# Causal mask of two attention layers: from products on TensorE to the maximum pass on VectorE

## The chip, the cores and the metric

One core of a Trainium2 chip runs the kernel. The core has a matrix engine (TensorE, PE in the profile; its weight loads are listed as PEld), a vector engine (VectorE, DVE), a scalar engine (ScalarE, ACT), a general engine (GpSimd, POOL) and a queue engine (SyncE, SP) that issues the transfers. SBUF is the working memory, PSUM the memory of eight banks into which TensorE writes. The metric is the device time of one execution in microseconds.

## The reference

A decoder trunk of two layers over 512 tokens, width 1024, 16 heads of 64, in float32. Layer 0 mixes tokens by sparse attention with three branches (compressed blocks, selected blocks, window), weighted by gates for each head. At this size selected blocks and window both cover all earlier tokens, so each of these branches is causal softmax attention. Layer 1 is attention with forget gates. Each layer is followed by a gated MLP with a short causal convolution, and each sublayer by a layer norm. What matters here is the masked softmax:

```
def masked_softmax(s, mask):
    s = jnp.where(mask, s, -jnp.inf)
    m = jnp.max(s, axis=-1, keepdims=True)
    m = jnp.where(jnp.isfinite(m), m, 0.0)
    e = jnp.exp(s - m)
    d = jnp.sum(e, axis=-1, keepdims=True)
    return e / jnp.where(d > 0, d, 1.0)
...
# layer 0, window branch (selected branch alike), one chunk of queries
s_w = jnp.einsum('bgrqd,bgkd->bgrqk', qr, k_band) * scale
p_w = masked_softmax(s_w, win_mask)
o_w = jnp.einsum('bgrqk,bgkd->bgrqd', p_w, v_band)
# layer 1, one block of 128 queries
logits = einsum('bhqd,bhkd->bhqk', q[:, :, s0:s1], k[:, :, :s1]) * scale
logits = logits + cum[:, :, s0:s1, None] - cum[:, :, None, :s1]
p = masked_softmax(logits, arange(s0, s1)[:, None] >= arange(s1)[None, :])
```

## The kernel before

Attention is cut into units. A unit is one head, one branch and one tile of 128 queries; query tile i (0 to 3) sees (i+1) x 128 keys, so a unit's scores are 128 rows by 128, 256, 384 or 512 columns, and only the last 128 columns hold masked places. The sparse layer has 128 units (u = 0 to 127), 32 for each group of four heads; the forgetting layer has 64 (u = 128 to 191), 8 for each pair of heads.

The steps of a unit u, each on one engine:

1. TensorE, scores (`nsa_scores`, `fox_scores`): two products into PSUM bank 2 or 3 (by u's parity), split in a high and a low part for precision, then a third, the mask (`mask`, line 1041): a bf16 identity times a bf16 triangle of 0 and -1e30, added into the last 128 columns. The mask product signals `s_sc`. Before it writes, the unit waits until the exponential of unit u-2 has read the same bank (`s_ex`).
2. VectorE, `unit_max` (line 1454): a reduction over the scores in PSUM into `negmax`, the negated maximum.
3. ScalarE, `unit_exp` (line 679): exp(score - maximum) from PSUM into the SBUF tile `prob` (three buffers, u mod 3), and the row sums. It waits for the maximum, and from the fourth unit on for the transposes of unit u-3, which read the same buffer of `prob`.
4. VectorE takes the reciprocal of the row sums (line 1460). In the sparse layer POOL scales the probabilities with it and the gate (line 523); in the forgetting layer VectorE scales them (line 1467).
5. TensorE transposes `prob` in blocks of 128 (`turn`, line 1089) into PSUM; ScalarE copies the high part (`unit_hi`, line 686), VectorE subtracts it for the low part (`unit_lo`, line 1471).
6. TensorE multiplies pairs of units with the values (`pv`, lines 1102 to 1105).

Every engine runs its instructions in the order in which they are written; waits are on semaphores. The order is written by hand: in iteration u TensorE issues the scores of unit u+2, then a slice of a weight product (`kstep`, lines 927 to 929: the projections of the next group or pair), the value products of an earlier pair of units, and the transposes of unit u. VectorE does the maximum of u+2, the reciprocal (and scaling) of u+1 and the low part of u-1, with the steps of the compressed branch, the rotations and the head sums in between. In the last sparse group and the last forgetting pair there are no `kstep` slices left; a few products of the output projection take some of their places. Weights come by SP's queue in chunks of 512 KB into four buffers; ScalarE copies a chunk's high part (line 585) and POOL subtracts it (line 466, in parts on line 514 in the sparse loop).

The constants are loaded at the start: an identity, the 128 x 128 triangle `causal`, and a mask for the compressed branch. VectorE makes bf16 copies of the first two (`identb`, `causalb`), and TensorE waits for them (`s_cst` at 4) before the attention. `work` is a scratch area of five tiles of 512 columns; the fifth, `swapped`, later takes the exchanged halves for the rotations, which SP moves (`swap_halves`).

Of the kernel before, what the change touches and what calls it, by code (L numbers as in the profile page):

```python
# [25 lines left out]
BF16 = mybir.dt.bfloat16  # L26
ALU = mybir.AluOpType
ACT = mybir.ActivationFunctionType
AX = mybir.AxisListType

P = 128
D, SEQ, DEPTH = 1024, 512, 2
# [16 lines left out]
NEG = -1e30  # L49
# [24 lines left out]
def build_trunk(nc, t, out):  # L74
    with ExitStack() as ctx:
        def sb(name, shape, dt=F32):
            return ctx.enter_context(nc.sbuf_tensor(name, shape, dt))
# [10 lines left out]
        ident = sb("ident", [P, P])  # L88
        identb = sb("identb", [P, P], BF16)
        causal = sb("causal", [P, P])  # L90
        causalb = sb("causalb", [P, P], BF16)
        cmask = sb("cmask", [P, QT, 2, CS])
# [13 lines left out]
        negmax = sb("negmax", [P, 4])  # L106
        psumrow = sb("psumrow", [P, 4])
# [10 lines left out]
        ps = ctx.enter_context(nc.psum_tensor("ps", [P, 8, 512], F32))  # L118
# [41 lines left out]
        qs, ks, kw, vv, qf = ([nsa[2 + n], nsa[7 + n]] for n in range(5))  # L160
# [127 lines left out]
        def _(sp):  # L288
            small = [
                (ident[:, :], t["c_ident"]), (causal[:, :], t["c_causal"]), (cmask[:, :, :, :], t["c_cmask"]),  # L290
            ]
# [35 lines left out]
            def swap_halves(n):  # L327

                rn, k = n - (n + 2) // 4, n % 4
                src = tmpf if k == 0 else qf[n // 4 % 2][:, k - 2, :]  # L330
                q = HD // 2
                sp.wait_ge(s_pf, n + 1)
                if rn:

                    sp.wait_ge(s_r2, rn)
                for b in range(4):
                    sp.dma_start(swapped[b * q:(b + 1) * q, :], src[(b ^ 1) * q:((b ^ 1) + 1) * q, :]).then_inc(s_sr, 16)
# [232 lines left out]
        def _(act):  # L570
# [102 lines left out]
            def unit_exp(u, i):  # L673

                act.wait_ge(s_nm, u + 1)
                if u >= 3:
                    act.wait_ge(s_pt, u - 2)
                n, b = (i + 1) * P, u % 4
                nc.scalar.activation(prob[:, u % 3, 0:n], ps[:, BS + u % 2, 0:n], ACT.Exp,  # L679
                                     bias=negmax[:, b:b + 1], accum_out=psumrow[:, b:b + 1]).then_inc(s_ex, 1)  # L680

# [243 lines left out]
        def _(pe):  # L925
# [113 lines left out]

            def mask(bank, i, stop=True):  # L1040
                return nc.tensor.matmul(ps[:, bank, i * P:(i + 1) * P], identb[:, :], causalb[:, :], start=False, stop=stop)  # L1041

            def nsa_scores(u):
                g, v = u // 32, u % 32
                h, i, br = v // 8, v % 4, v % 8 // 4
                par = g % 2
                if v % 8 == 0:

                    pe.wait_ge(s_pl, 4 * g + 3 + h // 2)
                    if h == 0:  # L1050
                        pe.wait_ge(s_sw[par], 32 * (g // 2 + 1))
                if u >= 2:
                    pe.wait_ge(s_ex, u - 1)
                n, b = (i + 1) * P, BS + u % 2
                for part in range(2):
                    nc.tensor.matmul(ps[:, b, 0:n], qs[par][:, h, i * P:n], (ks, kw)[br][par][:, part, 0:n], start=part == 0, stop=False)  # L1056
                mask(b, i).then_inc(s_sc, 1)

# [71 lines left out]

            pe.wait_ge(s_cst, 4)
            pe.wait_ge(s_cmpr, 1)
# [170 lines left out]
            def fox_scores(u, v, par, pair, rows_landed):  # L1303

                h, i = v // 4, v % 4
                if v == 0:
                    pe.wait_ge(s_pl, NSA_ITEMS + 3 * pair + 2)
                    pe.wait_ge(s_bl[par], rows_landed)
                if v == 4:
                    pe.wait_ge(s_plb, pair + 1)  # L1310
                pe.wait_ge(s_ex, u - 1)
                n, b = (i + 1) * P, BS + v % 2
                nc.tensor.matmul(ps[:, b, 0:n], fqs[par][:, h, i * P:n], fkd[par][:, h, 0, 0:n], start=True, stop=False)
                nc.tensor.matmul(ps[:, b, 0:n], fqb[par][:, h, i * P:n], fkd[par][:, h, 1, 0:n], start=False, stop=False)
                mask(b, i).then_inc(s_sc, 1)

# [67 lines left out]
        def _(dve):  # L1384
# [6 lines left out]
            dve.wait_ge(s_ld[0], 16)  # L1391
            nc.vector.tensor_copy(identb[:, :], ident[:, :]).then_inc(s_cst, 1)
            for k in range(KB):
# [28 lines left out]
            for n in range(2):  # L1422
                dve.wait_ge(s_ld[1 + n], 16)
            nc.vector.tensor_copy(causalb[:, :], causal[:, :]).then_inc(s_cst, 1)
            cmp_blocks(1)
# [26 lines left out]
            def unit_max(u, i):  # L1452
                dve.wait_ge(s_sc, u + 1)
                nc.vector.tensor_reduce(negmax[:, u % 4:u % 4 + 1], ps[:, BS + u % 2, 0:(i + 1) * P], AX.X, ALU.max, negate=True).then_inc(s_nm, 1)  # L1454

# [298 lines left out]
def shape_constants():  # L1754

    import numpy as np
    f = np.float32
# [8 lines left out]
    return {  # L1766
        "c_ident": np.eye(P, dtype=f), "c_causal": np.where(k <= q, 0.0, NEG).astype(f),
        "c_cmask": np.ascontiguousarray(np.stack([seen, seen], axis=2)),
# [21 lines left out]
```

## Time and profile before

| | |
|---|---|
| median of 3 runs | 1435.7 us (1435.67 to 1437.13) |
| the profiled execution | 1436.59 us, span 1434.8 us |
| busy: PE, DVE, ACT, POOL | 1365.8, 695.5, 671.3, 625.2 us |
| sparse units | about 92 to 366 us of the span |
| forgetting units | about 812 to 1017 us of the span |

The profile is one execution, taken by the hardware profiler. A matmul's end is modelled and consecutive matmuls overlap, so the time that one costs TensorE is read from the start of one to the start of the next, or from the chain of waits, where each piece holds only its own share. The chain is followed back from the last instruction: at each step to what released it, or to the instruction before it on its engine. An engine that idles off this chain costs nothing.

### The profile page before, as it was taken

How to read it: one execution, taken by the hardware profiler on the slowest of the kernel's cores; microseconds unless marked ns; L12 is line 12 of the kernel's file. 1: busy time of each engine (PE TensorE's matmuls, PEld its weight loads, DVE VectorE, ACT ScalarE, POOL GpSimd, SP SyncE). 2: the span in 40 equal slices, each digit the busy share in tenths (PEclk: the TensorE clock that was granted, in tenths of full speed). 3: DMA queues.
4: the chain of work that ended last, by engine and by line, in shares of the span. 5: the costliest groups of instructions: out<-in, count | busy, mean ns of one | idle time of the engine just before them, and what ended most of it. 6: DMA issues, size and time to landing. Idle time of an engine off the chain costs nothing.

```text
span 1434.8 us, 20012 instructions
## 1 busy us (share of the span) xinstructions
PE 1365.8 (95%) x7050; PEld 1120.4 (78%) x7050; DVE 695.5 (48%) x1312; ACT 671.3 (47%) x1249; POOL 625.2 (44%) x406
## 2 busy tenths in 40 slices
PE   8979999988999999999999999999999999999997
PEld 6857777767788888888888787887788888888886
DVE  3346776767374344341008577778384434342006
ACT  4346767666334444443113567677334444443110
POOL 2366767674335444444444222323334444444441
PEclk9999999999999999999999999999999999999999
DMA  9432221211423333334222322121423333334221
GB/s 285 96 74 53 45 52 45 54 43 30 148 59 103 102 102 88 102 97 135 91 89 75 95 68 69 46 76 60 167 68 91 100 101 91 100 93 142 88 74 58
DMA packets 170237, 127.59 MB, mean 89 GB/s; under 512 B 24032, under 2 KB 155860, under 8 KB 170164
## 3 DMA queue, kind: packets, MB, share of 16 engines
q1 hardware_dynamic: 170164, 126.63, 30.1%
q8 instruction: 44, 0.72, 0.2%
q14 instruction: 29, 0.24, 0.1%
HBM read 116.98 MB, written 4.39 MB: 85 GB/s over the span
## 4 chain that ended last, share of the span: by engine, by line
PE 76%; DVE 14%; issue 3%; ACT 2%; POOL 2%; DMA 1%; SPq 1%; DVEq 0%; POOLq 0%; ACTq 0%
PE ps L927 15%; PE ps L929 14%; PE ps L928 14%; PE ps L1189 6%; PE ps L1191 6%; PE ps L1188 6%; PE ps L1089 3%; PE ps L1103 2%; DVE xt L1611 2%; DVE ptl L1471 2%; DVE prob L1467 1%; DVE negmax L1454 1%; PE ps L1056 1%; DVE xt L1601 1%; DVE stats L1605 1%
## 5 line engine op out<-in xcount | busy, mean ns | idle before, releaser
L466 POOL TENSOR_TENSOR wl<-raw,wh 128x1024 fp32r<-128x1024 f32 x178 | 432.4, 2432 | 668.7 <-ACT wh L585 668.5
L927 PE MATMUL ps<-xh,wh 128*128 128x512 f32 x968 | 391.8, 405 | 0.0
L929 PE MATMUL ps<-xh,wl 128*128 128x512 f32 x968 | 379.0, 392 | 0.0
L928 PE MATMUL ps<-xl,wh 128*128 128x512 f32 x968 | 377.9, 390 | 0.0
L585 ACT ACTIVATE wh<-raw 128x1024 fp32r<-128x1024 f32 x192 | 201.8, 1052 | 199.9 <-PE ps L1191 190.9
L929 PEld LDWEIGHTS ps<-xh,wl 128*128 128x128 f32 x968 | 182.1, 188 | 39.0
L927 PEld LDWEIGHTS ps<-xh,wh 128*128 128x128 f32 x968 | 184.1, 190 | 32.7 <-issue 0.2
L928 PEld LDWEIGHTS ps<-xl,wh 128*128 128x128 f32 x968 | 182.9, 189 | 32.3
L1632 DVE SCALAR_TENSOR_TENSOR work<-ps,conv,work 128x511 f32<-128x511 f32 x88 | 66.0, 750 | 221.2 <-ACT work L807 155.9
L679 ACT ACTIVATE prob<-ps,negmax 128x128 f32<-128x128 f32 x192 | 101.0, 526 | 84.6 <-DVE negmax L1454 82.5
L1189 PE MATMUL ps<-wl,gh 128*128 128x512 f32 x352 | 139.6, 396 | 0.0
L1188 PE MATMUL ps<-wh,gh 128*128 128x512 f32 x352 | 138.5, 394 | 0.0
L1601 DVE SCALAR_TENSOR_TENSOR xt<-xt,ps 128x512 f32<-128x512 f32 x32 | 20.5, 682 | 242.7 <-PE ps L1191 242.5
L1454 DVE TENSOR_REDUCE negmax<-ps 128x1 f32<-128x128 f32 x192 | 93.3, 487 | 85.0 <-PE ps L1041 82.9
L523 POOL TENSOR_SCALAR prob<-prob,rinv,gate 128x128 f32<-128x128 f32 (+3 forms) x128 | 87.3, 682 | 75.1 <-DVE rinv L1460 72.8
L1191 PE MATMUL ps<-wh,gl 128*128 128x512 f32 x352 | 110.7, 395 | 0.0
L686 ACT ACTIVATE pth<-ps 128x128 fp32r<-128x128 f32 x192 | 83.2, 433 | 54.0 <-PE ps L1089 52.6
L1089 PE MATMUL ps<-ident,prob 128*128 128x128 f32 x480 | 89.6, 285 | 17.8 <-DVE ptl L1471 9.8
L1471 DVE TENSOR_TENSOR ptl<-ps,pth 128x128 fp32r<-128x128 f32 x192 | 92.0, 480 | 2.8 <-ACT pth L686 1.8
L1089 PEld LDWEIGHTS ps<-ident,prob 128*128 128x128 f32 x480 | 56.8, 144 | 36.3 <-POOL prob L523 19.5
L810 ACT ACTIVATE gh<-work 128x512 f32 (+1 forms) x44 | 27.8, 632 | 119.2 <-DVE work L1644 119.2
L1188 PEld LDWEIGHTS ps<-wh,gh 128*128 128x128 f32 x352 | 66.1, 188 | 16.4
(198 smaller groups left out, 2084.7 us busy)
## 6 DMA issues: line engine op xcount, KB each, us to landing
raw<-in_ffn_w_up SPq DMA_DIRECT2D x88, 512.0 KB, 3.8
raw<-in_ffn_w_down SPq DMA_DIRECT2D x44, 512.0 KB, 3.5
raw<-in_fox_w_in SPq DMA_DIRECT2D x24, 512.0 KB, 4.1
raw<-in_nsa_w_in SPq DMA_DIRECT2D x12, 512.0 KB, 4.9
xt<-in_x SPq DMA_DIRECT2D x8, 512.0 KB, 5.0
raw<-in_nsa_w_in SPq DMA_DIRECT2D x16, 256.0 KB, 3.9
raw<-in_nsa_w_o SPq DMA_DIRECT2D x8, 512.0 KB, 3.9
raw<-in_fox_w_o SPq DMA_DIRECT2D x8, 512.0 KB, 3.5
```

What stands on the lines that cost most here:

```text
L466: nc.gpsimd.tensor_tensor(wl[:, slot, :, :], raw[:, slot, :, :], wh[:, slot, :, :].bitcast(F32), ALU.subtract).then_inc(s_wl, 1)
L585: nc.scalar.activation(wh[:, slot, :, :], raw[:, slot, :, :], ACT.Copy).then_inc(s_wh, 1)
L679: nc.scalar.activation(prob[:, u % 3, 0:n], ps[:, BS + u % 2, 0:n], ACT.Exp, bias=negmax[:, b:b + 1], accum_out=psumrow[:, b:b + 1]).then_ ...
L927: nc.tensor.matmul(o, ah, bh, start=start, stop=False)
L928: nc.tensor.matmul(o, ah, bl, start=False, stop=False)
L929: return nc.tensor.matmul(o, al, bh, start=False, stop=stop)
L1089: last = nc.tensor.transpose(ps[:, BT + u % 2, kt * P:(kt + 1) * P], prob[:, u % 3, kt * P:(kt + 1) * P], ident[:, :])
L1188: nc.tensor.matmul(ps[:, 2 * m + h, :], a_h, hi_w[:, cs], start=start, stop=False)
L1189: nc.tensor.matmul(ps[:, 2 * m + h, :], a_h, lo_w[:, cs], start=False, stop=False)
L1191: last = nc.tensor.matmul(ps[:, 2 * m + h, :], a_l, hi_w[:, h * 512:(h + 1) * 512], start=False, stop=stop)
L1454: nc.vector.tensor_reduce(negmax[:, u % 4:u % 4 + 1], ps[:, BS + u % 2, 0:(i + 1) * P], AX.X, ALU.max, negate=True).then_inc(s_nm, 1)
L1471: nc.vector.tensor_tensor(turned_blocks(ptl, i), ps[:, BT + u % 2, 0:(i + 1) * P].rearrange("p (k c) -> p k c", c=P), turned_blocks(pth, i ...
```

## The change

The mask products go, with the two bf16 constants. A bf16 row mask `seen` of 128 x 512 takes their place: 384 columns of zeros, then the triangle. Its last n columns are the mask of a unit with n columns. The constant is 128 x 512 float32 now, and loaded into the scratch tile `swapped`, from which VectorE converts it; SP's first exchange of halves waits for that conversion.

In place of the reduction VectorE runs one pass, `tensor_tensor_reduce`: out = (scores + mask) x -1, written to `prob` in SBUF, with the minimum of out as `negmax`. The exponential then works in place on `prob`, with scale -1. So the wait for `prob`'s earlier reader moves from ScalarE to VectorE, and TensorE's scores wait for the pass of unit u-2 (`s_nm`) instead of its exponential. The second score product signals `s_sc`.

```
@@ buffers @@
-        identb = sb("identb", [P, P], BF16)
-        causal = sb("causal", [P, P])
-        causalb = sb("causalb", [P, P], BF16)
+        seen = sb("seen", [P, SEQ], BF16)
@@ SP @@
-                (ident[:, :], t["c_ident"]), (causal[:, :], t["c_causal"]), (cmask[:, :, :, :], t["c_cmask"]),
+                (ident[:, :], t["c_ident"]), (swapped[:, :], t["c_causal"]), (cmask[:, :, :, :], t["c_cmask"]),
...
                 sp.wait_ge(s_pf, n + 1)
+                if not rn:
+                    sp.wait_ge(s_cst, 3)
@@ ScalarE, unit_exp @@
                 act.wait_ge(s_nm, u + 1)
-                if u >= 3:
-                    act.wait_ge(s_pt, u - 2)
                 n, b = (i + 1) * P, u % 4
-                nc.scalar.activation(prob[:, u % 3, 0:n], ps[:, BS + u % 2, 0:n], ACT.Exp,
-                                     bias=negmax[:, b:b + 1], accum_out=psumrow[:, b:b + 1]).then_inc(s_ex, 1)
+                nc.scalar.activation(prob[:, u % 3, 0:n], prob[:, u % 3, 0:n], ACT.Exp,
+                                     bias=negmax[:, b:b + 1], scale=-1.0, accum_out=psumrow[:, b:b + 1]).then_inc(s_ex, 1)
@@ TensorE @@
-            def mask(bank, i, stop=True):
-                return nc.tensor.matmul(ps[:, bank, i * P:(i + 1) * P], identb[:, :], causalb[:, :], start=False, stop=stop)
...
                 if u >= 2:
-                    pe.wait_ge(s_ex, u - 1)
+                    pe.wait_ge(s_nm, u - 1)
                 n, b = (i + 1) * P, BS + u % 2
                 for part in range(2):
-                    nc.tensor.matmul(ps[:, b, 0:n], qs[par][:, h, i * P:n], (ks, kw)[br][par][:, part, 0:n], start=part == 0, stop=False)
-                mask(b, i).then_inc(s_sc, 1)
+                    last = nc.tensor.matmul(ps[:, b, 0:n], qs[par][:, h, i * P:n], (ks, kw)[br][par][:, part, 0:n], start=part == 0, stop=part == 1)
+                last.then_inc(s_sc, 1)
...
-            pe.wait_ge(s_cst, 4)
...
-                pe.wait_ge(s_ex, u - 1)
+                pe.wait_ge(s_nm, u - 1)
...
-                nc.tensor.matmul(ps[:, b, 0:n], fqb[par][:, h, i * P:n], fkd[par][:, h, 1, 0:n], start=False, stop=False)
-                mask(b, i).then_inc(s_sc, 1)
+                nc.tensor.matmul(ps[:, b, 0:n], fqb[par][:, h, i * P:n], fkd[par][:, h, 1, 0:n], start=False, stop=True).then_inc(s_sc, 1)
@@ VectorE @@
-            nc.vector.tensor_copy(identb[:, :], ident[:, :]).then_inc(s_cst, 1)
...
-            nc.vector.tensor_copy(causalb[:, :], causal[:, :]).then_inc(s_cst, 1)
+            nc.vector.tensor_copy(seen[:, :], swapped).then_inc(s_cst, 1)
...
             def unit_max(u, i):
                 dve.wait_ge(s_sc, u + 1)
-                nc.vector.tensor_reduce(negmax[:, u % 4:u % 4 + 1], ps[:, BS + u % 2, 0:(i + 1) * P], AX.X, ALU.max, negate=True).then_inc(s_nm, 1)
+                if u >= 3:
+                    dve.wait_ge(s_pt, u - 2)
+                n = (i + 1) * P
+                nc.vector.tensor_tensor_reduce(out=prob[:, u % 3, 0:n], in0=ps[:, BS + u % 2, 0:n], in1=seen[:, SEQ - n:SEQ], scale=-1.0, scalar=3e38,
+                                               op0=ALU.add, op1=ALU.min, accum_out=negmax[:, u % 4:u % 4 + 1]).then_inc(s_nm, 1)
@@ constants @@
-        "c_causal": np.where(k <= q, 0.0, NEG).astype(f),
+        "c_causal": np.concatenate([np.zeros((P, SEQ - P), f), np.where(k <= q, 0.0, NEG).astype(f)], axis=1),
```

## Rows read from the trace of the kernel before

**Rows 1.** The profile's page: rate in 40 slices; the chain's shares by engine
```profile
GB/s 285 96 74 53 45 52 45 54 43 30 148 59 103 102 102 88 102 97 135 91 89 75 95 68 69 46 76 60 167 68 91 100 101 91 100 93 142 88 74 58
...
PE 76%; DVE 14%; issue 3%; ACT 2%; POOL 2%; DMA 1%; SPq 1%; DVEq 0%; POOLq 0%; ACTq 0%
```
**Rows 2.** Stretches: us; PE, PEld, DVE, ACT, POOL busy (count); granted clock, DMA share, GB/s
```profile
133.10:167.35 34.25, 32.01 (x204) 25.42 (x204) 24.34 (x65) 23.62 (x61) 22.88 (x27) 1.00 0.14 32
...
306.10:340.19 34.09, 26.29 (x162) 21.13 (x162) 22.74 (x64) 22.34 (x58) 20.23 (x25) 0.90 0.15 45
...
917.05:943.41 26.36, 25.51 (x144) 21.23 (x145) 20.59 (x42) 18.78 (x41) 7.17 (x3) 1.00 0.23 62
996.26:1017.00 20.74, 15.72 (x93) 11.52 (x94) 18.05 (x36) 12.33 (x28) 5.13 (x2) 1.00 0.23 76
```
**Rows 3.** Groups by form, PE, DVE, ACT: busy us, mean ns; idle before, releaser
```profile
L1041 PE MATMUL ps<-causalb,identb 128*128 128x128 bf16 x192 | 45.2, 235 | 0.0
...
L1454 DVE TENSOR_REDUCE negmax<-ps 128x1 f32<-128x512 f32 x48 | 32.8, 684 | 14.7 <-PE ps L1041 14.2
L1471 DVE TENSOR_TENSOR ptl<-ps,pth 128x512 fp32r<-128x512 f32 x48 | 32.6, 679 | 0.8 <-ACT pth L686 0.6
...
L1689 DVE TENSOR_TENSOR_SCAN fcum<-fone,fz 16x512 f32<-16x512 f32 x1 | 1.2, 1211 | 0.0
...
L679 ACT ACTIVATION_READ_ACCUMULATOR prob<-ps,negmax 128x1 f32 x192 | 37.1, 193 | 0.0
...
L686 ACT ACTIVATE pth<-ps 128x512 fp32r<-128x512 f32 x48 | 28.7, 597 | 16.2 <-PE ps L1089 15.5
...
L804 ACT ACTIVATE work<-work 128x512 f32<-128x512 f32 x44 | 27.8, 632 | 79.2 <-DVE work L1635 79.2
```
**Rows 4.** Chain in order of time (start us, us, what): mask products, first and last
```profile
95.39 0.13 PE ps L1041
...
204.48 0.07 PE ps L1041
204.56 0.29 PE ps L927
204.85 0.23 PE ps L928
...
987.73 0.07 PE ps L1041
```
**Rows 5.** The same chain: maxima, first and last, and a one-column instruction
```profile
93.64 0.21 DVE negmax L1454
...
99.74 0.08 DVE rinv L1460
...
1007.51 0.56 DVE negmax L1454
```
**Rows 6.** The same chain where the two loops begin
```profile
93.87 0.47 ACT prob L679 x2
...
94.38 1.01 PE ps L1056 x2
...
814.59 0.20 ACT prob L679
```
**Rows 7.** The same chain at the stop of a forgetting pair
```profile
967.39 1.83 DVE prob L1467
```
**Rows 8.** POOL in order of time at that stop: start us, us, instruction
```profile
966.75 2.39 POOL L466 TENSOR_TENSOR wl<-raw,wh 128x1024 fp32r<-128x1024 f32 x1 [7.33 <-ACT wh L585]
```
**Rows 9.** Line 1471's instructions: shortest, median, longest ns
```profile
L1471 DVE TENSOR_TENSOR ptl<-ps,pth x192: 271/481/693, 99.7 to 1015.5; 128x128 fp32r<-128x128 f32 x48, 128x256 fp32r<-128x256 f32 x48, 128x384 fp32r<-128x384 f32 x48, 128x512 fp32r<-128x512 f32 x48
```
**Rows 10.** DVE in order of time at the mask's conversion
```profile
45.60 0.16 DVE L1424 CAST causalb<-causal 128x128 bf16<-128x128 f32 x1
...
53.91 4.18 DVE L1408 TENSOR_TENSOR kp<-kc,pe 128x248 f32<-128x248 f32 x4 [5.80 <-ACT kc L615]
```
**Rows 11.** One stretch with the lower clock, columns as in rows 2
```profile
305.56:312.38 6.82, 6.28 (x27) 5.79 (x28) 3.42 (x11) 2.92 (x8) 3.22 (x4) 0.50 0.25 76
```

More of the change, by code:

```diff
@@ L1766, in shape_constants @@
     return {
-        "c_ident": np.eye(P, dtype=f), "c_causal": np.where(k <= q, 0.0, NEG).astype(f),
+        "c_ident": np.eye(P, dtype=f), "c_causal": np.concatenate([np.zeros((P, SEQ - P), f), np.where(k <= q, 0.0, NEG).astype(f)], axis=1),
         "c_cmask": np.ascontiguousarray(np.stack([seen, seen], axis=2)),
```

## The prediction

> **What bounds the kernel now.** I read the chain that ended last first: TensorE holds 76% of the span and VectorE 14% [rows 1], so a product that leaves TensorE is worth its streaming time wherever TensorE is on that chain, and nothing elsewhere. The busy times by stretch come next. The change lives in two loops: the 128 units of the sparse layer (92 to 366 us) and the 64 units of the forgetting layer (812 to 1017 us). In a normal stretch of the sparse loop TensorE is busy 32.0 of 34.25 us while VectorE has 24.3; without interleaved weight products (306 to 340 us) it falls to 26.3 of 34.1. A normal pair of forgetting heads has 25.5 of 26.36 us, and the last pair 15.7 of 20.7 with VectorE at 18.1 [rows 2]. So there are three regimes: TensorE nearly saturated, TensorE and VectorE taking turns, and VectorE alone. I then counted, in the chain itself, how often the two lines that the change touches stand on it: of the 192 mask products (L1041) 58 in the sparse loop and 37 in the forgetting loop (first and last in [rows 4]), and of the 192 maxima (L1454) 35 and 6, first and last in [rows 5].
>
> **What a mask product costs on TensorE.** It is listed at 235 ns [rows 3], but that is mostly pipeline. In the chain it holds 0.07 us, and the weight product behind it holds 0.29 instead of the 0.23 of the next one [rows 4], so it costs 0.07 + 0.06 = 0.13 us. Over all 192 that is 25 us, the gain if TensorE never waited. Only those on the chain count. Sparse loop: 58, of which I strike 10, about one in six, where TensorE would arrive at a scaled or transposed block before POOL or VectorE has it; 48 x 0.13 = 6.2 us. Forgetting loop: every normal pair has one stop, where a VectorE scaling of 128 columns takes 1.83 us [rows 7], beside POOL's 2.39 us subtraction of a weight chunk that starts 0.64 us before it and ends with it [rows 8]. The end of that subtraction is set by ScalarE's copy before it, so the three masks inside the stop are worth nothing and five of eight are; the 37 on the chain are these (six pairs of five, and seven in the first). 37 x 0.13 = 4.8 us. Together 11.0 us.
>
> **What the new pass costs on VectorE.** The maximum over 512 columns takes 684 ns, and a two-operand pass that reads PSUM and SBUF and writes SBUF takes 679 [rows 3]; the addition and the write are therefore free, and so is the second read (no SBUF-side conflict with POOL: that two-operand pass never took more than 693 ns in 192 executions [rows 9]). What the trace does not show is how this engine hands out an accumulated value. Bounds: 0, if the maximum leaves with the pass as it does in the reduction; 0.19 us, if a separate read-out is needed and nothing overlaps it, as ScalarE's is listed (193 ns [rows 3]); far above, a pass that carries a running value at the speed of the scan, 1211 ns against 684 [rows 3], or 0.53 us over 512 columns and 0.33 us over the mean of 320. I take 0.10 us: a read-out as a second small instruction, nearest to the 0.08 us that a one-column instruction adds on VectorE behind a maximum [rows 5], with a little for the later signal. On the chain that is 41 x 0.10 = 4.1 us. ScalarE shows such a read-out behind each exponential [rows 3]. The Trainium skill (VectorE: DVE Perf Modes, section "Two Vector instructions with no wait between them") says the same of VectorE: an operation that also writes out its accumulator is two instructions. By its Vector Engine (DVE) Microarchitecture Reference (section "Measured stream behaviour on trn2") an instruction has a fixed cost of about 75 ns; by that the term would be 3.1 us and the sum 1 us better, as an estimate.
>
> **The exponential** now reads SBUF. ScalarE's 512-column passes take 632 ns from SBUF and 597 from PSUM [rows 3]: 0.035 us each. Fifteen executions stand on the chain in the sparse loop: 0.5 us lost. In the forgetting loop it is covered by the stop of [rows 7].
>
> **The earlier release.** The scores of unit u+2 now wait for the maximum of unit u, not its exponential. In steady state neither wait binds. At the two loop entries it does: the exponential of the first unit holds 0.47 us and the scores start right behind it [rows 6]. Starting after the maximum saves 0.47 less the later maximum, 0.10, so some 0.35 at each entry: 0.7 us (at least 0, if the work behind waits for the exponential anyway; at most 0.9).
>
> **Edits at nothing.** The new wait of the maximum for the transposes of unit u-3 is met before it is asked: TensorE, in order, issues the transposes of u-3 ahead of the scores of u, for which the same instruction waits. Without that cover the low parts and scalings queued behind the maximum on VectorE would be late, and the transposes and value products that wait for them. The mask row is 256 KB instead of 64: at the first slice's 285 GB/s [rows 1] that is 0 to 0.7 us later for the loads behind it, the weights of later products; their cover is the products that TensorE already has in its queue, so I take 0. The wider conversion to bf16 replaces one at 45.60 us; four more short passes follow and then VectorE idles 5.80 us [rows 10], so some 0.3 us more is covered. SP's new wait for that conversion stands before its first exchange of halves, which follows a copy of a product that starts only after this idle time; the weight loads behind it on SP are not held. The conversion of the identity, now gone, ran while VectorE waited for the input.
>
> **Sum**, against the profiled execution's own 1436.59 us (span 1434.8): -11.0 + 4.1 + 0.5 - 0.7 = -7.1, so 1429.5. The median of the runs is 0.9 lower, so I predict 1428.6. With the read-out at 0 the gain is 11.2, at 0.19 it is 3.4; the likeliest case's own range is 1424 to 1433.
>
> **Rivals.** (1) VectorE takes the place of TensorE: with the read-out, or the signal after it, at 0.2 to 0.35 us, 41 x 0.27 eats the whole 11.2 and the time stays, about 1435.7. For it: 41 maxima are on the chain, and the last pair is VectorE's alone. Against it: a small instruction adds only 0.08 [rows 5]. (2) Slower: the new pass runs at the scan's rate, with the running value carried from element to element. Place: the 35 maxima on the sparse loop's chain and the last pair; price 0.33 + 0.10 on each, 41 x 0.43 = 17.6, minus 11.2, so 6.4 slower: 1442. It decides from 0.27 us a maximum upward. For it: it is the one row that carries a value on. Against it: the reduction carries one too, at 684. (3) Slower by the clock: the granted clock fell to 0.50 for 6.8 us around 306 us [rows 11], after the stretch with the longest stops; the five comparable stops earlier in the sparse loop kept 1.00, as the first stretch of [rows 2]. Fewer products and the same stops could let it fall there too. At half clock 6.28 us of products [rows 11] are worth 3.1 at full, so a fall costs up to 3.1 us; two cancel the gain, all five give 1444. (4) TensorE bound everywhere: all 192 masks at 0.13, minus the 4.6 that VectorE and ScalarE lose, plus 0.7: 21 faster, 1415. Against it: the stops of [rows 7] and the share of VectorE in [rows 2].
>
> **How the numbers follow.** Forecast 0.64; rival 1 0.15; rival 2 0.10; rival 3 0.06; rival 4 0.05. What a measurement can tell here is about 0.2%, 2.9 us. The forecast and rival 4 are faster (0.69), rival 1 is the same (0.15), rivals 2 and 3 slower (0.16). The range takes the forecast, rival 1 and part of the rivals beyond: 1424 to 1438.
>
> **What would show it.** Right: no L1041; the weight product behind the scores at 0.23 us in the chain; a short read-out behind each new pass, adding about 0.1 us start to start; normal forgetting pairs about 0.65 us shorter (26.36 to 25.7), with their one stop a little longer; the sparse stretches nearly as long as before (34.25 to about 34). Wrong: a new pass well over 0.7 us at 512 columns, an idle time of VectorE ended by POOL in front of it, more stretches at a clock of 0.50, or stops of TensorE ended by the transposes' low part where there were none.

## The result: 2.5 us, where 7 were forecast

The median of 12 runs is 1433.7 us (1432.18 to 1437.42), beside 1436.24 us (1435.25 to 1437.6) of 12 runs of the kernel before on the same chip: a ratio of 0.9981, 95% interval 0.9972 to 0.9990. That is 2.5 us, or 0.19%: the interval lies below 1, so the change does gain, but little. The forecast was 1428.6, some 7 us below before. The profiled execution took 1433.76 us with a span of 1432.0, 2.83 less than that of before, so the two traces show this difference and can be laid side by side.

The chain of waits by engine, from the page of the changed kernel, to be read against [rows 1]:

```profile
PE 74%; DVE 13%; issue 5%; ACT 3%; POOL 2%; DMA 1%; SPq 1%; DVEq 0%; POOLq 0%; ACTq 0%
```

TensorE has lost two points of the chain, VectorE one, and "issue", where nothing that the profile names was waited for, has gained two. The same four stretches as in [rows 2], moved to where the same units lie now:

```profile
133.84:168.34 34.50, 30.70 (x188) 24.87 (x188) 25.45 (x81) 23.96 (x61) 22.34 (x27) 1.00 0.14 32
309.95:344.11 34.16, 24.76 (x146) 19.76 (x146) 23.33 (x80) 22.77 (x58) 20.29 (x25) 0.90 0.16 47
915.82:941.59 25.77, 24.66 (x136) 20.94 (x137) 20.73 (x50) 18.96 (x41) 7.16 (x3) 1.00 0.23 63
993.21:1014.17 20.96, 16.22 (x88) 12.82 (x89) 18.26 (x42) 12.62 (x28) 5.11 (x2) 0.92 0.26 77
```

The forgetting pair went from 26.36 to 25.77, as forecast. The normal sparse stretch has 16 products fewer and 1.3 us less busy time on TensorE, and yet is 0.25 us longer. So the loss is in the sparse loop. The groups by form on VectorE and ScalarE, to be read against [rows 3]:

```profile
L1451 DVE CUSTOM_DVE_ANT_0 prob<-ps,seen 128x512 f32<-128x512 f32 x48 | 32.8, 684 | 13.8 <-PE ps L1309 11.5 <-PE ps L1052 2.1
...
L1451 DVE DVE_READ_ACCUMULATOR2_ANT negmax<- 128x1 f32 x192 | 15.8, 82 | 0.0
...
L1504 DVE TENSOR_TENSOR cstat<-cstat,low 128x8 f32<-128x8 f32 x8 | 7.3, 917 | 0.3
...
L678 ACT ACTIVATE prob<-prob,negmax 128x512 f32<-128x512 f32 x48 | 34.4, 717 | 26.0 <-DVE negmax L1451 25.8
```

The new pass takes 684 ns at 512 columns, as the reduction did, and a read-out of 82 ns follows it. The row that was not expected is the third: L1504, the floor of the compressed branch's sums (a maximum with 1e-30 over 8 columns), has a mean of 917 ns. It is L1506 before, and the change does not touch it.

**Where the time went.** To place it, I took from both traces the start of the first transpose (L1089, now L1085) of each unit and subtracted. Ordinary sparse units are shorter by 0.12 us, and a few stops give some of that back. Then, at units 16, 32, 48, 64, 80, 96 and 112, the step from the unit before is longer by 0.65 to 0.66 us each time, 4.61 us in all. The instructions in order of time there, VectorE and GpSimd (start us, us, instruction), in the kernel before:

```profile
161.53 0.17 DVE L1506 TENSOR_TENSOR cstat<-cstat,low 128x8 f32<-128x8 f32 x1
161.61 0.42 DVE L1454 TENSOR_REDUCE negmax<-ps 128x1 f32<-128x256 f32 x1
...
160.90 0.77 POOL L523 TENSOR_SCALAR prob<-prob,rinv,gate 128x512 f32<-128x512 f32 x1
161.63 1.00 POOL L514 TENSOR_TENSOR wl<-raw,wh 128x384 fp32r<-128x384 f32 x1
```

and in the changed kernel:

```profile
162.01 0.97 DVE L1504 TENSOR_TENSOR cstat<-cstat,low 128x8 f32<-128x8 f32 x1
162.90 0.41 DVE L1451 CUSTOM_DVE_ANT_0 prob<-ps,seen 128x256 f32<-128x256 f32 x1
...
161.22 0.76 POOL L524 TENSOR_SCALAR prob<-prob,rinv,gate 128x512 f32<-128x512 f32 x1
161.96 0.99 POOL L515 TENSOR_TENSOR wl<-raw,wh 128x384 fp32r<-128x384 f32 x1
```

Before, the floor started 0.10 us ahead of GpSimd's weight subtraction and took 0.17 us. Now it starts 0.05 us behind it and ends with it, after 0.97 us; unit 33's maximum, queued behind it on VectorE, starts 0.89 us after the floor instead of 0.08. The hold lies on the chain of waits (start us, us, what), in the kernel before

```profile
161.53 0.17 DVE cstat L1506
161.70 0.33 DVE negmax L1454
```

and in the changed kernel:

```profile
162.01 0.04 DVE cstat L1504
162.04 0.86 issue
162.90 0.41 DVE prob L1451
```

From the maximum of unit 32 (159.97 before, 160.38 after) to the floor it is 1.63 us instead of 1.56, since the exponential in between is released 0.03 us later and is 0.03 longer, while GpSimd's subtraction comes 0.08 sooner after the same maximum. The two orders fit the Trainium skill (SBUF — State Buffer, section "Who interferes with whom"): of a VectorE instruction with two SBUF inputs and a GpSimd instruction that reads SBUF, whichever starts first holds the shared ports to its end, and the other waits. The trace agrees, with 0.17 on one side of that order and 0.97 on the other.

The theory to test (A): a 0.15 us shift of a tiny step turned its order against GpSimd, and that took back 4.6 us. Its rivals: (B) the gain went into falls of TensorE's clock at stops, of which the profile after has more; (C) read-outs and later exponentials eat it in every unit alike.

### The profile page after: what moved, and what is told of

Read it like the earlier page. It is cut to its first block, busy times and chain, and to the rows that moved or that the text cites. A ratio compares the mean times of both kernels' runs of the same rounds, so it can differ in the third digit from the quotient of the medians.

```text
span 1432.0 us, 19821 instructions
## 1 busy us (share of the span) xinstructions
PE 1350.4 (94%) x6858; PEld 1115.3 (78%) x6858; DVE 705.3 (49%) x1503; ACT 676.2 (47%) x1249; POOL 622.0 (43%) x406
## 4 chain that ended last, share of the span: by engine, by line
PE 74%; DVE 13%; issue 5%; ACT 3%; POOL 2%; DMA 1%; SPq 1%; DVEq 0%; POOLq 0%; ACTq 0%
PE ps L926 14%; PE ps L928 14%; PE ps L927 14%; PE ps L1184 6%; PE ps L1186 6%; PE ps L1183 6%; PE ps L1085 3%; DVE ptl L1469 2%; PE ps L1099 2%; DVE xt L1609 2%; DVE prob L1451 2%; DVE xt L1599 1%; DVE stats L1603 1%; PE ps L1229 1%; PE ps L1224 1%
## 5 line engine op out<-in xcount | busy, mean ns | idle before, releaser
L926 PE MATMUL ps<-xh,wh 128*128 128x512 f32 x968 | 383.1, 396 | 0.0
L678 ACT ACTIVATE prob<-prob,negmax 128x128 f32<-128x128 f32 x192 | 107.2, 559 | 84.9 <-DVE negmax L1451 82.5
L1451 DVE CUSTOM_DVE_ANT_0 prob<-ps,seen 128x128 f32<-128x128 f32 x192 | 93.5, 487 | 70.8 <-PE ps L1052 47.3
L524 POOL TENSOR_SCALAR prob<-prob,rinv,gate 128x128 f32<-128x128 f32 (+3 forms) x128 | 83.9, 656 | 79.9 <-DVE rinv L1458 77.5
L1085 PE MATMUL ps<-ident,prob 128*128 128x128 f32 x480 | 90.8, 289 | 27.0 <-DVE ptl L1469 17.2
L1085 PEld LDWEIGHTS ps<-ident,prob 128*128 128x128 f32 x480 | 57.4, 145 | 50.7 <-POOL prob L524 29.4
```

Source lines behind the costliest of these rows:

```text
L678: nc.scalar.activation(prob[:, u % 3, 0:n], prob[:, u % 3, 0:n], ACT.Exp, bias=negmax[:, b:b + 1], scale=-1.0, accum_out=psumrow[:, b:b + ...
L926: nc.tensor.matmul(o, ah, bh, start=start, stop=False)
L1085: last = nc.tensor.transpose(ps[:, BT + u % 2, kt * P:(kt + 1) * P], prob[:, u % 3, kt * P:(kt + 1) * P], ident[:, :])
L1451: nc.vector.tensor_tensor_reduce(out=prob[:, u % 3, 0:n], in0=ps[:, BS + u % 2, 0:n], in1=seen[:, SEQ - n:SEQ], scale=-1.0, scalar=3e38, o ...
```

## The experiments

The table collects the differences against the profile of before, in us, by the starts of the units: the seven held turns, the step to unit 59, the rest of the span up to unit 127, the stretch from there to unit 130 (it takes in the first feed-forward stage and the way into the forgetting loop), that loop up to unit 184, and what follows. A span is that of one profiled execution; the medians stand with each run below.

| kernel | seven turns | unit 59 | rest to 127 | 127 to 130 | 130 to 184 | 184 to end | span |
|---|---|---|---|---|---|---|---|
| changed | +4.61 | +1.19 | -2.70 | -2.01 | -4.14 | +0.22 | -2.83 |
| e1, exponential ahead | +0.02 | +0.40 | -4.05 | -1.67 | -4.08 | +0.21 | -9.17 |
| e2, the same in before | 0.00 | 0.00 | -1.32 | -0.19 | -0.08 | +0.01 | -1.59 |
| e3, forgetting alone | 0.00 | 0.00 | -0.02 | -2.15 | -4.21 | +0.19 | -6.20 |
| e4, sparse alone | +4.59 | +0.44 | -3.17 | -0.07 | -0.16 | -0.01 | +1.63 |
| e6, no masks | -0.01 | -0.11 | -5.35 | -0.19 | -4.05 | +1.29 | -8.42 |
| e9, floor behind, in before | +4.52 | 0.00 | -0.31 | -1.01 | -0.06 | -0.01 | +3.13 |
| e12, floor of one input | +4.56 | +0.58 | -1.80 | -2.21 | -4.08 | +1.54 | -1.41 |

The column "rest to 127" swings by 1.3 us between e2 and e3, whose sparse loops do the same as that of before: falls of the clock, which differ from one execution to the next. It is not read to better than that. The 1.3 and 1.5 us in the last column of e6 and e12 go with 3.41 us at half clock just behind the forgetting loop.

**e1: the floor's feeder ahead of the exponential.** On ScalarE the compressed exponential waits only for a step that is done by then; it stood behind the unit's exponential.

```
-                    for x in ([0, 1, 2] if u == 0 else [v + 2]):
-                        ...  unit_exp(uu, uu % 4)
                     if w == 6 and u // 8 % 2 and u + 2 < NSA_UNITS:
                         cmp_exp(u // 16 + 1)
+                    for x in ([0, 1, 2] if u == 0 else [v + 2]):
+                        ...  unit_exp(uu, uu % 4)
```

> The changed kernel with one pair of steps swapped on ScalarE: in the sparse layer, at the seventh of every eight units of an odd head, the compressed branch's exponential is issued ahead of the unit's exponential instead of behind it. Nothing is left out. Theory A (VectorE's floor of the compressed sums, 128x8, two SBUF inputs, now starts 0.05 us behind GpSimd's weight subtraction instead of 0.10 us ahead of it, takes 0.97 us instead of 0.17, and the maximum queued behind it makes seven turns, units 16, 32, ... 112, 0.66 us later each): the floor starts some 0.4 us earlier, takes 0.17 us again, and the time falls by 7 x 0.66 = 4.6 us, to about 1429 us, some 7 us below the kernel before. Theory B (the gain is lost in falls of TensorE's clock at stops): no change, 1433.7 us. Theory C (the read-out and the longer exponential eat the gain in every unit alike): no change either, at most 0.5 us.

Measured: 1428.26 us, ratio 0.9953 (0.9936 to 0.9969). Against the changed kernel that is 5.4 us by the medians and 4.0 by the two ratios, around the 4.6 of theory A. The seven held steps are gone. VectorE and GpSimd in order of time at the same place:

```profile
160.84 0.56 DVE L1504 TENSOR_TENSOR cstat<-cstat,low 128x8 f32<-128x8 f32 x1
161.32 0.41 DVE L1451 CUSTOM_DVE_ANT_0 prob<-ps,seen 128x256 f32<-128x256 f32 x1
...
160.62 0.77 POOL L524 TENSOR_SCALAR prob<-prob,rinv,gate 128x512 f32<-128x512 f32 x1
161.35 1.00 POOL L515 TENSOR_TENSOR wl<-raw,wh 128x384 fp32r<-128x384 f32 x1
```

One detail missed: the floor takes 0.56 us, not 0.17. It now falls into GpSimd's scaling, 0.22 us after its start, and waits for its end, but goes ahead of the subtraction, and the maximum starts 0.48 us after it instead of 0.89. (In the kernel before the floor starts inside that scaling too, 0.14 us before its end.) B and C expected no change, so neither is the cause of these 4.6 us.

**e2: the same swap in the kernel before.**

> Control: the kernel before with the same swap of the compressed exponential and the unit's exponential on ScalarE. Nothing is left out. Theory A: in the kernel before the floor already starts ahead of GpSimd's subtraction and takes 0.17 us, so the swap has nothing to give: within 0.7 us of the kernel before. If the swap is simply a better order whatever the change: 2 to 5 us faster than before.

Measured: 1435.62 us, ratio 0.9999 (0.9990 to 1.0008). The swap gives nothing where the floor was in front already; the gain of e1 belongs to the change.

**e9: the floor pushed behind in the kernel before.** The converse, with nothing of the change in it.

```
                 dve.wait_ge(s_csum, j + 1)
+                for r in range(2):
+                    nc.vector.reciprocal(warm[:, 16 * r:16 * r + 16].bitcast(F32), low[:, 1, :])
```

> The kernel before with two VectorE instructions more in each of the eight calls of the compressed sum: two reciprocals of 128x8 into a tile that nobody reads by then, behind the wait for the sum and ahead of its floor, so that the floor itself starts later (the run with one reciprocal ahead of that wait moved it by nothing: it stood 0.11 us ahead of GpSimd's subtraction as before). Nothing is left out. From that run's rows, reciprocal to floor 0.12 us, the floor starts about 0.24 us later, 0.14 us behind the start of the subtraction. Theory A: it then takes 0.8 to 0.9 us instead of 0.17, and seven turns come about 0.66 us later: 4 to 6 us slower than before, about 1441 us. Theory C (VectorE's time is paid as such): 7 x 0.24 = 1.7 us slower at most.

Measured: 1440.27 us, ratio 1.0031 (1.0021 to 1.0041): slower by 5.0 us by the medians, 4.5 by the ratio. VectorE and GpSimd:

```profile
162.64 0.95 DVE L1508 TENSOR_TENSOR cstat<-cstat,low 128x8 f32<-128x8 f32 x1
163.51 0.41 DVE L1454 TENSOR_REDUCE negmax<-ps 128x1 f32<-128x256 f32 x1
...
162.56 1.00 POOL L514 TENSOR_TENSOR wl<-raw,wh 128x384 fp32r<-128x384 f32 x1
```

0.08 us behind the subtraction, 0.95 us long, and seven turns later by 0.64 to 0.65 us. Two instructions of 0.27 us together, eight times in the run, cost over twice what theory C allows.

**e12: another form of the floor in the changed kernel.**

```
-                nc.vector.tensor_tensor(cstat[:, 2, :], cstat[:, 2, :], low[:, 1, :], ALU.max)
+                nc.vector.tensor_scalar(cstat[:, 2, :], cstat[:, 2, :], 1e-30, None, ALU.max)
```

> The changed kernel, its order of steps as it is, with the floor of the compressed sums as an operation of one SBUF input and a constant (a maximum with 1e-30) in place of one of two SBUF inputs. Nothing is left out. If GpSimd's subtraction holds only operations of two SBUF inputs: the floor takes under 0.2 us, the seven turns come 0.66 us earlier, about 1429 us. If it holds the operation of one input too (the forgetting layer's scaling of one SBUF tile took 1.83 us beside a subtraction of 2.39 us in the kernel before): the floor takes 0.97 us as now, no change from 1433.7 us.

Measured: 1434.71 us, ratio 0.9992 (0.9982 to 1.0002), and seven steps of 0.64 to 0.66. The line's own durations (shortest, median, longest ns):

```profile
L1504 DVE TENSOR_SCALAR cstat<-cstat x8: 579/970/978, 90.2 to 338.0; 128x8 f32<-128x8 f32 x8
```

This `tensor_scalar`, float32 from SBUF to SBUF with one tensor input, is held just the same. The section of the Trainium skill named above lists `tensor_scalar` among the operations that can take the shared ports; the 970 ns agree. The cure is the order, not the form.

**e3 and e4: the change in one layer alone.** The code chooses by the unit's number between the old and the new form of scores, maximum, exponential and release.

```
+        def in_pass(u):
+            return u >= NSA_UNITS          # e3;  u < NSA_UNITS in e4
...
+                if not in_pass(u):
+                    last = mask(b, i)
```

> The new pass in the forgetting layer alone; the sparse layer keeps the mask products, the reduction and the exponential from PSUM. Nothing is left out. Theory A (all of the loss stands in the sparse loop, the forgetting loop gains 0.62 us in each pair): 8 x 0.62 = 5.0 us faster than before, 1431.2 us, within 1 us, faster than the whole change. Theory B (clock falls): the two ends of the forgetting loop decide, 3.5 to 6.5 us faster. Theory C (the cost is in every unit alike): about half of the whole change, 1.3 us faster.

> The new pass in the sparse layer alone; the forgetting layer keeps the mask products, the reduction and the exponential from PSUM. Nothing is left out. Theory A: the sparse loop as in the changed kernel, 3.1 us longer than before of which 4.6 us are the seven held turns: 1 to 3.5 us slower than before, about 1438.5 us. Theory B: as much as the clock takes at its entry, 1 us slower. Theory C: about half of the whole change, 1.3 us faster.

Measured: e3 1432.38 us, ratio 0.9974 (0.9965 to 0.9984), 3.7 us faster; e4 1438.21 us, ratio 1.0012 (1.0003 to 1.0021), 2.1 us slower. Each table row has the steps of the changed kernel in its own loop and none in the other; the sum of the two, -1.6, agrees with the whole change's -2.5 within the intervals. The change gains in one loop and loses in the other. In e3 theory A expected 5.0, and 3.7 is a little over the 1 us that it allowed.

**e6: the masks alone.** The mask products go, and nothing comes in their place: the kernel leaves the masking inside the diagonal blocks out.

```
-                mask(b, i).then_inc(s_sc, 1)
+                last.then_inc(s_sc, 1)
```

> The kernel before without the 192 mask products and with nothing in their place: the scores inside each block of 128 columns that holds the diagonal are left unmasked, so that part of the computation is left out. It gives the price of the masks alone. By the forecast's terms: 48 on the path in the sparse loop and 37 in the forgetting loop, at 0.13 us each: 6.2 + 4.8 = 11.0 us faster than before, about 1425 us; the changed kernel with the swapped exponential (1428.3) then shows about 3 us of read-outs and later exponentials. Rival: the masks lie on the path less often and the read-outs cost nothing: 8 us faster, the same as the swapped kernel. A held floor in the sparse loop would show as steps of 0.66 us at units 16, 32, ... and be told apart by them.

Measured: 1429.0 us, ratio 0.9947 (0.9930 to 0.9965), 7.3 us and not 11. The stretches that answer to the first and third of [rows 2]:

```profile
132.70:166.35 33.65, 30.48 (x188) 25.00 (x188) 24.33 (x65) 23.58 (x61) 22.77 (x27) 1.00 0.15 34
909.13:934.93 25.80, 24.69 (x136) 20.94 (x137) 20.66 (x42) 18.80 (x41) 7.16 (x3) 1.00 0.24 64
```

and the first of them in e1, with masks gone and the new pass in:

```profile
133.24:167.10 33.86, 30.55 (x188) 24.82 (x188) 25.31 (x81) 24.07 (x61) 22.34 (x27) 1.00 0.15 34
```

By the starts of the units, a half of 16 sparse units that no fall of the clock touches is 0.59 to 0.66 us shorter than before without masks, in the mean of four 0.62; in e1 it is 0.39 to 0.44, in the mean of three 0.42. The six normal forgetting pairs are 0.61 us shorter in the mean without masks, and 0.62 in e1: there the read-outs cost nothing. In the sparse loop the 0.20 between the two looked like their price. But in e6 another floor of the compressed branch, that of the maxima, had gone ahead of GpSimd by itself (0.15 us instead of 1.15), so the comparison was not clean. e8 and e13 settle it.

**e8 and e13: that other floor moved**, one unit earlier on VectorE, right behind the reduction that feeds it; e8 in e1's kernel, e13 in the kernel before.

```
                 nc.vector.tensor_reduce(cstat[:, 0, :], csm[:, :, :], AX.X, ALU.max).then_inc(s_cmax, 1)
-
-            def cmp_difference(j):
                 dve.wait_ge(s_cmax, j + 1)
                 nc.vector.tensor_tensor(cstat[:, 1, :], cstat[:, 0, :], low[:, 0, :], ALU.max).then_inc(s_cfl, 1)
+
+            def cmp_difference(j):
                 dve.wait_ge(s_cfl, j + 1)
```

> The changed kernel with the swapped exponential, and with the floor of the compressed maxima (128x8, two SBUF inputs) put one unit earlier on VectorE, right behind the reduction that makes them, instead of behind the next unit's maximum and reciprocal, where it starts 0.05 us after GpSimd's rotation and takes 1.26 us. Nothing is left out. Theory A carried on (such a floor is free ahead of GpSimd and dear behind it): it takes 0.15 us there, and if a turn hangs on it seven halves gain up to 0.4 us each, 1425.5 to 1428 us. If no turn hangs on it: no change from 1428.3 us, the floor's duration falls all the same.

> The kernel before with the floor of the compressed maxima one unit earlier on VectorE, as in the run that moved it in the changed kernel. Nothing is left out. It tells what a sparse half of 16 units without masks (0.62 us shorter) is made of, since there this floor went ahead of GpSimd by itself and took 0.15 us instead of 1.15. Reading M: the masks alone are worth 0.42 a half and the freed floor 0.20; then this kernel's undisturbed halves are 0.20 us shorter than before, some 1.4 us in all, and the read-outs with the later exponentials cost nothing in the sparse loop. Reading R: the masks are worth 0.62, the freed floor gives nothing without the new pass, and the read-outs cost 0.20 a half, 1.6 us in all; then the halves are as long as before, and so is the kernel.

Measured: e8 1427.69 us, ratio 0.9938 (0.9924 to 0.9951); e13 1435.1 us, ratio 0.9995 (0.9983 to 1.0008). The moved floor takes 0.40 us in e8, not the 0.15 expected, and 0.27 in e13. The 1.4 us at stake are too few for the ratios, but the undisturbed halves say it: in e13 five of them are 0.19 to 0.24 us shorter than before, so the freed floor alone gives 0.20. (At the end of its sparse loop the floor of the sums starts 0.10 us behind GpSimd's subtraction and takes 0.93 us, and the step to unit 112 is 0.65 us longer: a turned order once more, and again without the new pass.) In e8 three are 0.60 to 0.64 shorter, as in e6. So reading M holds: masks 0.42 a half, freed floor 0.20, and the read-outs with the later exponentials about 0.01 by e8. In e11 below, where this floor went ahead by itself too (0.15 us), three halves are 0.50 to 0.56 shorter, so up to 0.1 a half, or 0.7 us in the loop, is not excluded. In the whole sparse loop the masks are worth some 8 x 0.42 = 3.4 us.

**e7: the old release of the score bank**, in e1's kernel.

```
-                    pe.wait_ge(s_nm, u - 1)
+                    pe.wait_ge(s_ex, u - 1)
```

> The changed kernel with the swapped exponential, and with the scores' release as it was before: the score bank is waited for by the exponential's semaphore instead of the maximum's. Nothing is left out. By the forecast's term: 0.7 us slower than with the earlier release, at the entries of the two loops alone, 1429.0 us. Rival: the earlier release is used in every unit, 2 us slower or more. Rival: it gives nothing, as the score products wait for nothing else anyway, no change.

Measured: 1430.28 us, ratio 0.9954 (0.9940 to 0.9968), the ratio of e1. No difference is resolved; 0.7 us lies inside the interval. The traces show one at the way into the forgetting loop (units 127 to 130): +0.01 us against before with the old release, -1.67 in e1. The stretch at half clock there, first in e7 (6.83 us), then in e1 (3.41 us), columns as in [rows 2]:

```profile
812.83:819.66 6.83, 6.55 (x18) 4.90 (x19) 5.12 (x16) 5.58 (x16) 2.37 (x1) 0.50 0.89 230
```

```profile
811.32:814.73 3.41, 3.06 (x10) 2.53 (x11) 2.84 (x13) 2.88 (x9) 0.71 (x1) 0.50 1.08 295
```

It lasted 3.41 us in five of the six profiles with the new release in that loop, and in one of the nine with the old. The earlier start itself is the smaller part: between e10 and e11, which both have 6.83 us there, the difference is 0.44. Most of the gain goes with the shorter stretch: e9, with the old release and 3.41 us, is 1.01 shorter than before.

**e5: the one that went astray, and e10, which explains it.** e5 put one reciprocal ahead of the wait for the sum in the kernel before, writing to a new tile of 32 bytes per partition.

```
+        spare = sb("spare", [P, QT * 2])
...
                 nc.vector.tensor_reduce(cstat[:, 2, :], csm[:, :, :], AX.X, ALU.add).then_inc(s_csum, 1)
+                nc.vector.reciprocal(spare[:, :], low[:, 1, :])
```

> The kernel before with one VectorE instruction more in each of the eight calls of the compressed sum: a reciprocal of 128x8, about 0.19 us, into a spare tile, between the sum and its floor. Nothing is left out. Theory A (the floor's order against GpSimd's weight subtraction decides): the floor, which starts 0.10 us ahead of the subtraction now, starts 0.09 us behind it, takes about 0.97 us instead of 0.17, and seven turns come some 0.7 us later: 4 to 6 us slower than before, about 1441 us, with nothing of the change in the kernel. Theory C (time on VectorE is paid as such): at most 8 x 0.19 = 1.5 us slower. No theory needs: no change, if the instruction lies beside a wait.

Measured: 1429.83 us, ratio 0.9958 (0.9945 to 0.9971): 6.5 us faster. The reciprocal lay inside the floor's own wait for the sum, so the floor stood 0.11 us ahead of the subtraction as ever; as a test of A it failed, and e9 took its place. But the trace has 2.4 and 2.6 us less in the two feed-forward stages, where no instruction differs. What does differ is the place of every tile declared behind the new one. e10 has the tile alone:

> The kernel before with a tile of 128x8 float32 more in SBUF, declared behind the weights' low halves, that no instruction touches: every tile declared behind it lies 32 bytes higher. Nothing is left out. The run with the reciprocal had this tile too, and its feed-forward down products came 0.2288 us apart instead of 0.2333. If the place of the tiles does that: 2.4 + 2.5 = 4.9 us faster than before in the two feed-forward stages, about 1431.4 us, the two attention loops as before. If it was the instruction, or the chance of one call's chip: no change.

Measured: 1429.71 us, ratio 0.9956 (0.9942 to 0.9969). The down products in 65 us of the first feed-forward stage, before and in e10 (one of three lines each):

```profile
L1188 PE MATMUL ps<-wh,gh 128*128 128x512 f32 x93 | 36.5, 393 | 0.0
```

```profile
L1189 PE MATMUL ps<-wh,gh 128*128 128x512 f32 x95 | 37.1, 390 | 0.0
```

Over all three lines the products start 0.2333 us apart before and 0.2289 in e10. The change itself moves no tile in this way: the three tiles that go and the one that comes both take 1024 bytes per partition in the same place, and the products of the changed kernel start 0.2333 us apart, as before. Why 32 bytes do that, and whether it is the stationary or the moving operand's place, was not tried.

**e11: both together**, e1's order and the untouched tile.

> The changed kernel with the swapped exponential and the same untouched tile of 128x8 float32 behind the weights' low halves. Nothing is left out. If the two effects lie in different stages and add: 7.7 us below before by the swap and 4.9 us by the place of the tiles, about 1423.5 us. If the tiles' place does nothing here: 1428.3 us.

Measured: 1423.9 us, ratio 0.9916 (0.9901 to 0.9931), 11.3 us below before by the medians and 12 by the ratio: within the intervals the two add, and this is faster than both kernels.

## Why the forecast missed

- **The step that failed: "edits at nothing".** The pass itself was priced for conflicts with GpSimd, from [rows 9], and there it holds: in 192 executions it never took more than 692 ns. But the forecast did not ask what a later maximum and exponential do to the small steps queued among them, though the floor (L1506) stands eight times, in all of its calls, on the chain of the kernel before. The 128x8 floor had 0.10 us in hand against GpSimd's subtraction; the change moved it by 0.15, and that cost 4.6 us, more than any gain the sparse loop had to give. The forecast named a stop of this very kind in the forgetting loop, [rows 7] beside [rows 8], and did not look for others.
- **The price of a mask: nearly right.** In TensorE's own stream, start to start, the mask holds 0.04 us and the weight product behind it 0.31 to 0.32; in the changed kernel that product holds 0.23 to 0.24 in 97 of 135 cases, so the mask cost 0.12, against 0.13 forecast. The chain of the changed kernel, which answers to [rows 4]:

```profile
970.97 0.23 PE ps L1308
971.20 0.24 PE ps L1309
971.44 0.23 PE ps L926
```

- **The count of masks in the sparse loop: too high.** 48 x 0.13 = 6.2 was forecast, and 3.4 came, or 28 masks at 0.12. That a product stands on the chain does not say that the next stop will end earlier too: the ordinary units gain 0.12 each and stops after them give much of it back. Striking 10 of 58 was not enough; half would have been. In the forgetting loop 0.65 a pair was forecast for the masks and 0.61 came.
- **The read-out: the instruction right, its cost not.** It is there, 82 ns long. But it starts at 160.60, before the pass ends (160.68), so that the chain holds only 0.02 us of it (start and us):

```profile
160.38 0.29 DVE prob L1451
160.68 0.02 DVE negmax L1451
160.70 0.02 issue
160.72 0.03 ACT prob L678
```

  From the start of a 128-column maximum to the exponential it is 0.34 us instead of 0.31 before: 0.03 each where 0.10 was taken. The count did not hold either: 53 of the new passes stand on the chain of the changed kernel, not 41. With the later exponential 4.6 us were forecast in all, and e6 beside e8, and the forgetting pairs, leave about nothing, e11 at most 0.7. The 0.06 us of both together cost something clear of doubt at one place only, the floor. The Trainium skill (VectorE: DVE Perf Modes, section "Two Vector instructions with no wait between them") has the two instructions as the trace does. The estimate from the 75 ns of its Vector Engine (DVE) Microarchitecture Reference (section "Measured stream behaviour on trn2") does not come out, since the two overlap.
- **The exponential: right by itself.** 512 columns take 717 ns from SBUF (L678 above) and took 681 from PSUM in the kernel before, 0.036 us more where 0.035 was forecast:

```profile
L679 ACT ACTIVATE prob<-ps,negmax 128x512 f32<-128x512 f32 x48 | 32.7, 681 | 26.3 <-DVE negmax L1454 26.2
```

- **The earlier release.** Forecast 0.7 at two entries. At the forgetting entry the profiles show more, through the clock; at the sparse entry they show nothing that stays: the half clock lasted 10.24 us there in the changed kernel, instead of 6.83, but also in e9 and e10, whose sparse loop has the old release. By time e7 resolves neither.
- **Smaller losses that were not forecast.** The step to unit 59 waits for an exchange of halves by DMA, which a 16 KB packet of the instruction queue now meets on its way: 1.19 us here, 0.40 to 1.19 in the six profiles with the new pass and release in the sparse loop, none where either is missing. And from 250.68 to 254.09 the clock stood at half, and the step to unit 71 is 1.09 us longer; that is rival 3 in small. It came back in e11 but not in e1, e4, e8 or e12, so it is no sure part of the change. A surer one is the last forgetting pair: from 1001.61 to 1005.02 the changed kernel has half clock where the kernel before has none, and the pair's granted clock is 0.92 instead of 1.00. Such a stretch stands in the last pair or just behind it in all eight profiles without masks in that loop, and in one of the seven with them (e9). So what rival 3 saw for the sparse loop came in the forgetting loop, and with it the sign "more stretches at a clock of 0.50". Here the part from unit 184 on is 0.22 longer; in e7, where the stretch lies later in the pair, 1.47.

So e1, at 1428.26, lands on the forecast's 1428.6, but by errors that cancel: 2.8 us too much for the masks in the sparse loop against some 4 too much for read-outs and exponentials, with the losses above. What adds up to the changed kernel's -2.83 in the profile: in the sparse loop masks -3.4, held turns +4.6, unit 59 +1.2, the other floor ahead by itself in two of six cases -0.4 (an estimate, from 0.20 each in e13), and some +1.1, unit 71's stop among it, that is not resolved further; from unit 127 on -5.9, where 4.5 was forecast. Of the other rivals, the first (VectorE takes TensorE's place) named the right outcome for a wrong reason: the read-out was to do it, and a held bookkeeping step did.

## What to carry to other kernels

When a change moves an engine's steps by even 0.1 us, list the short float32 SBUF-to-SBUF instructions of VectorE that run next to GpSimd, with their lead, and price a turned order at the length of GpSimd's instruction; in the profile it shows as a tiny group with a mean far above its shortest. To take such a loss back, move what feeds the small step, not its form, and see first that a turn hangs on it. And before an experiment adds a tile, remember that this alone may move the time, so put it behind all others or run it by itself.

## What the runs showed of the hardware

- A 128x8 VectorE operation: 0.17 us just ahead of a GpSimd subtraction, 0.95 to 0.97 us when it starts 0.05 to 0.08 us behind it, with two tensor inputs or with one. Behind a GpSimd rotation by 0.03 to 0.05 us the records show both, 0.15 us in two calls and 1.27 in four of the changed kernel: so small a distance does not tell the order.
- The pass with an accumulated result reads PSUM and SBUF, writes SBUF and reduces in 684 ns for 512 columns, the time of the plain reduction, and its read-out delays the signal by 0.03 us.
- A shift of tiles by 32 bytes in SBUF: 128x128x512 products at 0.2289 instead of 0.2333 us each, 5 us in this kernel.
- An instruction-queue packet of 16 KB took 0.9 to 1.6 us, and data packets behind it waited for it.
